# Seven more slots for streamed weight chunks in the second half of a decoder kernel

**Profiler page.** The page is one execution under the profiler, slowest core; times in us unless marked ns, Lnnn a source line. Parts: engine busy times, 40 slices in busy tenths (PEclk is TensorE's granted clock), DMA queues, the critical chain, the costliest instruction groups (busy, mean ns, idle before and its releaser), DMA issues. The chain is left out here.

```text
span 456.7 us, 7920 instructions; the slowest of 8 cores (454.0 to 456.7 us)
## 1 busy us (share of the span) xinstructions
PE 445.8 (98%) x2828; PEld 379.6 (83%) x2828; DVE 382.7 (84%) x643; ACT 307.6 (67%) x536; POOL 196.5 (43%) x219
## 2 busy tenths in 40 slices
PE   8899999999999999999999999999999999999996
PEld 8899999999999899999999999995655455554653
DVE  2877888897576999999999997768887788879995
ACT  5676578765444788878867664545772978778853
POOL 1415806666043113645644633227400266767720
PEclk9999999999999999999999999999999999999999
DMA  8999998661998897767667777747728889999991
GB/s 210 319 312 335 347 282 227 196 186 48 292 292 249 252 302 230 230 214 229 200 216 215 211 248 219 227 154 249 247 81 292 263 287 338 335 339 304 335 327 56
DMA packets 33534, 112.98 MB, mean 247 GB/s; under 512 B 3597, under 2 KB 6205, under 8 KB 33495
## 3 DMA queue, kind: packets, MB, share of 16 engines
q1 hardware_dynamic: 31120, 110.38, 76.8%
q10 hardware_dynamic: 2247, 2.05, 1.5%
q0 software_dynamic: 128, 0.05, 0.1%
HBM read 111.02 MB, written 1.45 MB: 246 GB/s over the span
## 5 line engine op out<-in xcount | busy, mean ns | idle before, releaser
L933 DVE TENSOR_TENSOR w_l<-raw_a,w_h 128x1024 fp32r<-128x1024 f32 x125 | 156.0, 1267 | 20.0 <-ACT w_h L641 19.7
L1363 PE MATMUL ps<-hn_s,w_h 128*128 128x392 f32 x480 | 141.9, 366 | 1.0 <-DVE w_l L933 1.0
L641 ACT ACTIVATE w_h<-raw_a 128x1024 fp32r<-128x1024 f32 x125 | 128.6, 1050 | 14.5 <-DMA raw_a<-stream 12.7
L1364 PE MATMUL ps<-hn_s,w_l 128*128 128x196 f32 x480 | 121.1, 252 | 0.0
L1364 PEld LDWEIGHTS ps<-hn_s,w_l 128*128 128x128 f32 x480 | 91.7, 191 | 0.0
L1363 PEld LDWEIGHTS ps<-hn_s,w_h 128*128 128x128 f32 x480 | 90.1, 188 | 1.1 <-DVE w_l L933 1.0
L1363 PE MATMUL ps<-act_s,w_h 128*128 128x392 f32 x304 | 88.8, 364 | 0.0
L1364 PE MATMUL ps<-act_s,w_l 128*128 128x196 f32 x304 | 76.7, 252 | 0.0
L933 DVE TENSOR_TENSOR w_l<-raw_b,w_h 128x1024 fp32r<-128x1024 f32 x54 | 67.0, 1266 | 10.1 <-ACT w_h L641 10.0
L641 ACT ACTIVATE w_h<-raw_b 128x1024 fp32r<-128x1024 f32 x54 | 54.8, 1049 | 8.1 <-DMA raw_b<-stream 8.0
L1364 PEld LDWEIGHTS ps<-act_s,w_l 128*128 128x128 f32 x304 | 58.1, 191 | 0.0
(11 more groups left out here) (192 smaller groups left out, 771.6 us busy)
## 6 DMA issues: line engine op xcount, KB each, us to landing
raw_a<-stream SPq DMA_DIRECT2D x134, 512.0 KB, 6.8
raw_b<-stream SPq DMA_DIRECT2D x64, 512.0 KB, 7.1
mix_w<-ws_t SPq DMA_DIRECT2D x4, 520.0 KB, 12.1
mix_b<-b_s SPq DMA_DIRECT2D x4, 392.0 KB, 12.8
rel_lines<-line_sb ACTq DMA_DIRECT2D x1, 1138.5 KB, 19.6
raw_a<-stream SPq DMA_DIRECT2D x4, 256.0 KB, 8.5
bias<-rel_lines ACTq DMA_DIRECT2D x1, 845.2 KB
first<-x_first SPq DMA_DIRECT2D x1, 544.0 KB, 3.7
```

The costliest lines, as they stand in the source:

```text
L641: act.activation(halves(c)[0], raw(c), ACT.Copy).then_inc(hi_split, 1)
L933: dve.tensor_tensor(halves(c)[1], raw(c), halves(c)[0].bitcast(F32), ALU.subtract)\
L1363: pe.matmul(both, stat_h, mov, start=start, stop=False)
L1364: return pe.matmul(both[:, 0], stat_l, mov_h, start=False, stop=stop)
```

**Timings so far.**

- Time, median of 3 runs (lowest to highest): 458.33 us (458.13 to 459.93)
- Profiled execution, its own time: 458.63 us
- Its span on the slowest core, and over the 8 cores: 456.7 us (454.0 to 456.7)
- Busy: TensorE, weight load, VectorE, ScalarE, GpSimd: 98%, 83%, 84%, 67%, 43%
- Granted TensorE clock, all cores: 1.00
- DMA, mean over the span: 247 GB/s
- Chain that ended last, largest part: DMA of a weight chunk into raw_a, 3% of the span

**Task.**

```python
def reference(x, ...):
    h = x
    for i in range(DEPTH):
        hn = rms_norm(h, mix_norm[i])
        if i % N_MIXERS == 0:
            h = h + sgu_mixer(hn, ...)
        else:
            h = h + swa_mixer(hn, ...)
        h = h + conv_glu_ffn(rms_norm(h, ffn_norm[i]), ffn_w_up[i], ...)
    return h

def swa_mixer(h, w_qkv, q_gain, k_gain, sinks, w_o, rel_bias):
    # q, k, v = split(h @ w_qkv), RMS norm of q and k, banded scores + bias
    p = jnp.exp(scores - m)
    p = (p / denom).astype(vb.dtype)
    o = jnp.einsum('bnhgqk,bnkhd->bnqhgd', p, vb).reshape(B, S, N_HEADS * HEAD_DIM)
    return o @ w_o

def conv_glu_ffn(h, w_up, conv_w, conv_b, w_down):
    a = h @ w_up
    # c = causal depthwise convolution of width 3 over a, plus conv_b
    g, val = jnp.split(c, 2, axis=-1)
    return (jax.nn.silu(g) * val) @ w_down
```

**Modification.** h, bias and pt each hold data that is no longer needed at some point of the attention layer. The change lays two, three and two raw slots over them and waits, before the first load into each, for the last reader. Two sets of four semaphores for the first mixer's tiles become one, since more semaphores are needed for the slots.

```diff
--- before.py
+++ after.py
@@ -58,8 +58,8 @@
 RING = 6
 UP_BANKS = (0, 3, 1)
 AHEAD = RING - 1
-RAW_A, RAW_B = 6, 4
-C_OPEN_B = C_OUT + 9
+RAW_A, RAW_B, RAW_H, RAW_S, RAW_P = 6, 4, 2, 3, 2
+C_OPEN_B, C_OPEN_H, C_OPEN_S, C_OPEN_P = C_OUT + 9, C_WO + 2, C_UP1 + 10, C_UP1 + 13
 
 
 G_U, G_UP0, G_UP1 = 0, GROUPS, GROUPS + PAIRS
@@ -129,7 +129,9 @@
 
     last, turns, plan = {}, {}, []
     for c in range(CHUNKS):
-        size = RAW_A + (RAW_B if c >= C_OPEN_B else 0)
+        size = RAW_A
+        for opened, more in ((C_OPEN_B, RAW_B), (C_OPEN_H, RAW_H), (C_OPEN_S, RAW_S), (C_OPEN_P, RAW_P)):
+            size += more if c >= opened else 0
         slot = min(range(size), key=lambda s: last.get(s, -1))
         turns[slot] = turns.get(slot, 0) + 1
         plan.append((slot, turns[slot], last.get(slot)))
@@ -245,6 +247,13 @@
         win = slice(LEAD, XW)
         own = slice(LEAD + Q0, LEAD + Q0 + NQ)
         plan = raw_slots()
+
+        def chunks_in(flat, n):
+            return flat[:, 0:n * CHUNK].rearrange("p (s n) -> p s n", s=n)
+
+        raw_h = chunks_in(first[:, PC_CONV:], RAW_H)
+        raw_s = chunks_in(bias[:].rearrange("p h n -> p (h n)"), RAW_S)
+        raw_p = chunks_in(pt[:].rearrange("p c t x n -> p (c t x n)"), RAW_P)
         head, rest = slice(0, CHUNK // 2), slice(CHUNK // 2, CHUNK)
 
         def halves(c):
@@ -254,9 +263,10 @@
 
         def raw(c):
             slot = plan[c][0]
-            if slot < RAW_A:
-                return raw_a[:, slot, :]
-            return raw_b[:, slot - RAW_A, :]
+            for part, size in ((raw_a, RAW_A), (raw_b, RAW_B), (raw_h, RAW_H), (raw_s, RAW_S), (raw_p, RAW_P)):
+                if slot < size:
+                    return part[:, slot, :]
+                slot -= size
 
         def blk(b):
             return slice(b * P, (b + 1) * P)
@@ -268,9 +278,8 @@
         rows_landed = sem("rows_landed")
         rel_landed = sem("rel_landed")
         x_landed = [sem(f"x_landed{d}") for d in range(2)]
-        raw_landed = [sem(f"raw_landed{i}") for i in range(RAW_A + RAW_B)]
-        ws_landed = [sem(f"ws_landed{i}") for i in range(len(MIX_AFTER))]
-        b_landed = [sem(f"b_landed{i}") for i in range(len(MIX_AFTER))]
+        raw_landed = [sem(f"raw_landed{i}") for i in range(RAW_A + RAW_B + RAW_H + RAW_S + RAW_P)]
+        mix_landed = [sem(f"mix_landed{i}") for i in range(len(MIX_AFTER))]
         lines_stored = sem("lines_stored")
         bias_landed = sem("bias_landed")
         out_stored = sem("out_stored")
@@ -417,6 +426,17 @@
                         sp.wait_ge(chunk_used, USED[before])
                     else:
                         sp.wait_ge(lo_split, SPLITS_BEFORE[before] + 1)
+                elif slot >= RAW_A + RAW_B + RAW_H + RAW_S:
+
+                    sp.wait_ge(o_full, 6)
+                elif slot >= RAW_A + RAW_B + RAW_H:
+
+                    sp.wait_ge(s_biased, HEADS)
+                elif slot >= RAW_A + RAW_B:
+
+                    sp.wait_ge(h_turned, 2)
+                    sp.wait_ge(q_gained, 1)
+                    sp.wait_ge(sq_added, FIRST_ADDS + 2 * KT)
                 elif slot >= RAW_A:
 
                     sp.wait_ge(gated_lo, GROUPS)
@@ -440,8 +460,8 @@
                     four = slice(4 * i, 4 * i + 4)
                     if i == 0:
                         sp.wait_ge(mean_ready, 1)
-                    sp.dma_start(mix_w[:, four, 0:WS_COLS], ws_t[i]).then_inc(ws_landed[i], 16)
-                    sp.dma_start(mix_b[:, four, :], b_s[i]).then_inc(b_landed[i], 16)
+                    sp.dma_start(mix_w[:, four, 0:WS_COLS], ws_t[i]).then_inc(mix_landed[i], 16)
+                    sp.dma_start(mix_b[:, four, :], b_s[i]).then_inc(mix_landed[i], 16)
             for j in range(2):
 
                 sp.wait_ge(added, j + 1)
@@ -507,7 +527,7 @@
                 pool.wait_ge(tail_joined, TAIL - 1)
                 for i in range(len(MIX_AFTER)):
                     four = slice(4 * i, 4 * i + 4)
-                    pool.wait_ge(b_landed[i], 16)
+                    pool.wait_ge(mix_landed[i], 32)
                     pool.tensor_tensor(mix_b[:, four, WIN - TAIL:], mix_b[:, four, WIN - TAIL:], tail_t[:, 0, four, :],
                                       ALU.add).then_inc(tail_placed, 1)
 
@@ -530,7 +550,7 @@
             pool.wait_ge(causal_cut, 2)
             pool.wait_ge(v_scaled, GROUPS // 2)
             for g in range(GROUPS):
-                pool.wait_ge(ws_landed[g // 4], 16)
+                pool.wait_ge(mix_landed[g // 4], 32)
                 w = mix_w[:, g, 0:WS_COLS]
                 pool.tensor_tensor(w, w, causal[:], ALU.mult).then_inc(mix_cut, 1)
             pool.wait_ge(vmean_ready, 1)
```

**Predicted.** TensorE was taken to set the pace in the last up-projection, with the stream falling behind only in the down-projection. Removing 0.8 + 0.35 = 1.15 us from 458.33 gave 457.2 us, range 455.8 to 458.8.

**After the run.** Run time stayed within half a per cent, down by 0.29%.

| | before | after |
|---|---|---|
| Time, median of 9 runs each | 458.27 us | 456.95 us |
| Ratio, 95% interval | | 0.9971 [0.9958, 0.9984] |
| Span of the profiled execution, slowest core | 456.7 us | 454.8 us |
| Spans over the 8 cores | 454.0 to 456.7 us | 452.8 to 454.8 us |

The kernel is faster by 0.29%, 1.3 us: less than half a per cent, and more than the uncertainty of the measurement. The prediction was 457.2 us.

The account below looks back on a forecast made before the run.

Parts of the forecast that it names:

- the spare time between 340 and 360 us: Before the last up-projection: DMA at a share of 0.75, about 5 us idle, which the change makes usable.
- a step of 6.33 us: Last up-projection: four chunks from 400.98 to 407.31 us, TensorE setting the pace and the weight stream just keeping up.
- half of one listed wait, 0.35 us: TensorE's 0.7 us wait for one ScalarE eviction, perhaps late through splits waiting for DMA; about half removed, 0.35 us.
- waits hidden in the matmul records: Waits within TensorE's apparently busy matmuls, needed for a gain above 2.3 us; faster by over 0.5% had chance 0.18.
- 0.8 us of waiting for split weights: TensorE's wait in two pieces, on the chain that ended last through the last weight chunk; all 0.8 us removed.
- the sum of 1.15 us: Total forecast gain: 0.8 us of split-weight waits plus 0.35 us of the eviction wait, taken from 458.33 us.
- 3.5 us behind over 22 chunks: Last down-projection: a chunk needs 1.40 us of matmuls but 1.56 us of DMA; ten slots and split ring absorb nearly all.
- the joined semaphores: Mixing tiles: the joined semaphore delays something that has a lead of several chunks; nothing counted.
- the wait for a free h: Loads into h: the wait delays something that has a lead of several chunks; nothing counted.
- an attention stage that runs dry: First load into h waits for gained queries, holding later chunks in SyncE's queue; about 2 us dry, 460.3 us.
- up to 11 us of stream in seven chunks: Seven more chunks loaded ahead, so the last down-projection should start with enough to cover its 3.5 us.

**Why the prediction was right, and where its reasons were not.**

The time was forecast as 457.2 us and measured as 456.95 us, within half a per cent of before as forecast and in the range. **The main cause is of the kind forecast:** extra slots let the loads run ahead while the DMA has time to spare, and the stream is then no longer late when it saturates. By 370 us the kernel after had moved 31.3 chunks since 306 us, the kernel before 27.7 (means of eight cores), and the nine steps of four chunks in the last up-projection took 55.28 us instead of 56.41 us. With half of the loads of the last up- and down-projection taken away and no new slot at all, the time was 456.97 us; with the seven slots opened only once the DMA was saturated, it was 458.53 us, as before. The forecast saw the spare time between 340 and 360 us. Of the 3.6 chunks won, 2.0 were moved before 340 us, and 1.2 between 355 and 370 us.

**The pace of the up-projection was misread.** The prediction took a step of 6.33 us for TensorE's own pace and said that the matmuls, filling 20.00 of 20 us, left nothing to win there. The pace is 6.13 us. The step it read held a stall of 0.20 us, and so did others: the nine steps between the first and the tenth turning (the transposes that end each step) took 55.49 to 57.05 us by core before and 55.27 to 55.29 us after. From 6.33 us it worked out that TensorE asks for 331 GB/s where the DMA gave 337, so that only the down-projection would outrun the stream. At 6.13 us TensorE asks for 342 GB/s, above the 327 GB/s that one core's DMA held from 370 to 440 us: the stream falls behind in the up-projection already. Most of the gain, 1.13 of 1.29 us on the mean of the cores in these two projections, came from this place, where the prediction allowed only half of one listed wait, 0.35 us. It named waits hidden in the matmul records only as a way to a gain above 2.3 us; they were there in this small one.

**Why the wait list did not show it.** In the kernel before, TensorE's timeline on core 3 reads, at one turning without a stall and at the next one with a stall:

```profile
373.36 0.39 PE L1443 MATMUL ps<-w_h,hn_s 128*69 128x512 f32 x1
373.60 0.41 PE L1718 MATMUL ps<-ident,fq_t 69*128 69x69 f32 x4
...
379.51 0.40 PE L1443 MATMUL ps<-w_h,hn_s 128*69 128x512 f32 x1
379.99 0.47 PE L1718 MATMUL ps<-ident,fq_t 69*128 69x69 f32 x4
```

The matmul has a record of 0.39 or 0.40 us, yet the next can begin 0.24 us after its start. At 379.51 it begins 0.48 us after: 0.24 us late, of which only 0.08 us lie outside a record. On core 3, 1.77 us were lost over the nine steps and the list of waits named 0.71 of them; on the mean of the cores it named 0.54 of 1.13 us. The Trainium skill, Perfetto Trace Analysis, section "Tensor Engine Instruction (MATMUL, LD_WEIGHTS)", says that the profiler doesn't observe the end of a TensorE instruction but estimates it from the instruction's size and a delay of SBUF. The trace agrees: records of 0.39 us on starts that lie 0.23 us apart.

**The listed waits were over-counted.** The prediction removed 0.8 us of waiting for split weights, in two pieces. A piece of 0.2 to 0.3 us is there on every core, before and after; the other, 0.52 us, was there on core 3 alone, whose wait list was read. On core 3 the stretch from the tenth turning to the last matmul shrank by 0.74 us, on the mean of the cores by only 0.16 us. So the term of 0.8 us roughly holds for the core that was read and not for the others. That the sum of 1.15 us came near the measured 1.32 us is in part luck: one term was too large and the other too small.

**The down-projection.** The stream was forecast to fall 3.5 us behind over 22 chunks, nearly all of it absorbed by the ten slots and the split ring. That it is nearly all absorbed holds: before, the stretch from the tenth turning on lost 0.73 us on one core, 0.31 and 0.20 us on two and at most 0.05 us on the others. The 3.5 us themselves were not measured.

**No cost is seen.** The forecast counted nothing for the joined semaphores and for the wait for a free h. With the semaphores joined and no slots the time was 0.999 of that before, interval 0.998 to 1.0001, and the first load into h went out 0.13 us after the load ahead of it had been issued. The slower end that was named, an attention stage that runs dry, did not come: the start of the up-projection's first turning is at 361.0 us on the mean after, 361.2 us before.

**More slots than needed.** The prediction counted up to 11 us of stream in seven chunks. On the mean 3.6 chunks were won, 5.8 us at 1.60 us each (0.524 MB at 327 GB/s). The five slots in the bias table and the turned probabilities alone gave 457.21 us with 1.5 chunks won, all of them after 340 us; the two in h alone gave 456.42 us with 2.3 chunks won, 2.0 of them before 340 us, while the DMA stayed idle for 1.9 us between 355 and 370 us (1.6 us before). In both kernels the nine steps took 55.27 to 55.44 us. So it is the lead that counts, and it can be won at either place.

**What to carry to other kernels.**

When a stream of weights runs at full rate in a late stage and that stage uses it up a little faster, its lateness is made earlier, where loads stand waiting for a slot. Work out how far the stream falls behind in that stage, and open slots before the saturation, and not in it, at any place where the DMA has idle time: here a lead of 1.5 chunks was enough, and 0.2 was not. On TensorE, compare the starts of a recurring instruction from step to step and from core to core, and take the smallest distance that keeps coming back for the pace: full busy time and an empty list of waits don't show that nothing is lost. If the spread of a stage over the cores is larger than the noise of its best core, something that they share or that they wait for is in it.

**What the runs showed of the hardware.**

- With all eight cores streaming in the kernel before, a core's DMA held 320 to 335 GB/s at a share of 0.98 to 1.00 between 370 and 440 us, and 327 GB/s on core 3. The Trainium skill, DMA: Bandwidth & Descriptors, section Specifications, gives about 358 GB/s as the limit of the memory for one core. The 327 GB/s held here are 0.91 of that. Single stretches of 5 us scatter widely around the held rate: two neighbours in the kernel after, between 345 and 355 us, show 404 and 292 GB/s on core 3 at shares of 1.01 and 1.02.
- Once the stream is on time, TensorE's nine steps take 55.27 to 55.29 us on eight cores, a spread of 0.02 us. The spread of 1.6 us before came from the loads alone: it is gone as well with ten slots and half the loads of the last up- and down-projection.
- Before the last up-projection, no load is issued for 14 us (326.30 to 340.28 us on core 3 after): SyncE issues the loads in order, and its longest wait there, 14.0 us, is for VectorE to finish the split of the chunk that holds the next load's slot. The DMA moved 2 GB/s between 335 and 340 us. The seven slots don't close this gap. With the stream on time TensorE loses nothing in the last two projections, so nothing is left to win there by closing it.
